# Forget-gate logits from one weight tile that holds both halves of its columns

## The edit

The forget tile gets the form of the "g" tile. Its high half is still made for all 128 columns per k. VectorE subtracts 32 columns per k and writes the low half into columns 32 to 63 of the same wh tile, where the weights are zero. `slot_gates` runs on it with width 128: per k one product of all 128 columns with HH and one of 32 columns with HL, 16 for 24. Rows 0 to 31 of the bank then hold high by high and high by low, and rows 32 to 63 low by high. VectorE brings the whole bank to CT as before. Since its operands must lie on the same partitions, rows 32 to 43 are moved by a transfer to CT_LOW, rows 0 to 11 of the space that CB has later, and VectorE adds them. `slot_128` has no other user and goes. The changed lines are:

```diff
+    CT_LOW = at("CT_LOW", [12, T], C0 + 26)
...
-        def slot_gates(tag, u, xh, xl, n, b, hi=nothing, lo=nothing):
+        def slot_gates(tag, u, xh, xl, n, b, hi=nothing, lo=nothing, width=64):
...
-                mm(bank[b][0:64, 0:n], w[:, k, 0:64], xh[:, k, 0:n], k == 0, False)
+                mm(bank[b][0:width, 0:n], w[:, k, 0:width], xh[:, k, 0:n], k == 0, False)
                 pe.wait_ge(lo(k))
                 i = mm(bank[b][0:32, 0:n], w[:, k, 0:32], xl[:, k, 0:n], False, k == 7)
...
-        slot_128("forget", feed.take(), HH, HL, T, 4, lambda k: done("h", "x0", k), lambda k: done("l", "x0", k))
+        slot_gates("forget", feed.take(), HH, HL, T, 4, lambda k: done("h", "x0", k), lambda k: done("l", "x0", k), 128)
...
+            elif PLAN[i][0] == "f":
+                w = gate_columns(u)
+                dve.wait_ge(done("high", u))
+                tt(w[:, :, 32:64], gate_rows(i), w[:, :, 0:32].bitcast(F32), ALU.subtract).then_inc(*by_dve("low", u))
+                by_dve.also("raw free", i)
...
-        feed.unit()
         dve.wait_ge(done("unit", "forget", 0), done("scale", "x0"))
         tt(CT[:, :], bank[4], R[:, :], ALU.mult).then_inc(*by_dve("kept", "forget", 0))
+        feed.unit()
+        dve.wait_ge(done("logits low"), done("kept", "forget", 0))
+        tt(CT[0:12, :], CT[0:12, :], CT_LOW[:, :], ALU.add).then_inc(*by_dve("logits"))
...
-        act.wait_ge(done("kept", "forget", 0))
+        act.wait_ge(done("logits"))
...
-        units(12)
+        units(3)
+        sp.wait_ge(done("kept", "forget", 0))
+        dma(CT_LOW[:, :], CT[32:44, :]).then_inc(*low_in("logits low"))
+        units(9)
```

More of the change, by code:

```diff
@@ L282, in build @@
         signal(n + "_in", 16) for n in ("cst", "rot", "filter", "del", "dft", "cx", "gk", "masks", "idft", "cb"))
-    rows_in, stored, stored_too = signal("rows_in", 16), signal("stored", 16), signal("stored_too", 16)
+    low_in, rows_in, stored, stored_too = signal("low_in", 16), signal("rows_in", 16), signal("stored", 16), signal("stored_too", 16)
     x_out = [signal("x_out%d" % i, 16) for i in range(4)]
```

## What the kernel has to compute

```python
h = rmsnorm(x, norm_g[i])
proj = h @ fox_w_in[j]                     # 12 of its columns are f_logit
log_f = jax.nn.log_sigmoid(f_logit + b_f)
c = jnp.cumsum(log_f, axis=1).transpose(0, 2, 1)
s = jnp.einsum('bhqd,bhkd->bhqk', qi, k) * scale
s = s + ci[..., None] - c[:, :, None, :]   # then causal mask and softmax
```

## The kernel as it stood

| | us |
|---|---|
| median of 3 runs | 1593.58 (1593.38 to 1594.43) |
| span of the profiled execution | 1591.6 |
| the median less this span | 1.98 |
| TensorE busy | 1582.3, 99% of the span |
| VectorE busy | 994.1, 62% |
| ScalarE busy | 761.6, 48% |
| GpSimd busy | 603.8, 38% |
| chain of work that ended last | TensorE 92%, VectorE 5%, ScalarE 1% |
| mean granted clock of TensorE | 0.999 of full speed |

### One profiled run, no edit

How to read it: one execution, slowest core, us unless ns; L and a number is a source line. 1 busy time by engine, 2 the same in 40 slices (tenths; PEclk the granted TensorE clock), 3 DMA queues, 4 the chain that set the end, 5 groups by cost and what they waited for, 6 DMA issues and landing times.

```text
span 1591.6 us, 21844 instructions
## 1 busy us (share of the span) xinstructions
PE 1582.3 (99%) x8856; PEld 1360.9 (86%) x8856; DVE 994.1 (62%) x1477; ACT 761.6 (48%) x1143; POOL 603.8 (38%) x301
## 2 busy tenths in 40 slices
PE   9999999999999999999999999999999999999998
PEld 7888898889888888888888777889888789999997
DVE  7888867676765365455553767782356785555554
ACT  7533443343432334555556465424435645555554
POOL 1003112221245334455556333453223225555552
PEclk9999999999999999999999999999999999999999
DMA  6554434343466423233333332132112233232321
GB/s 245 172 172 147 142 117 140 113 132 126 128 214 213 149 70 117 95 106 106 104 96 137 126 120 66 53 107 83 40 54 67 80 106 107 93 106 93 106 93 54
DMA packets 54413, 182.95 MB, mean 115 GB/s; under 512 B 6556, under 2 KB 7196, under 8 KB 53928
## 3 DMA queue, kind: packets, MB, share of 16 engines
q1 hardware_dynamic: 54024, 181.02, 34.6%
q10 hardware_dynamic: 288, 0.52, 0.1%
HBM read 174.42 MB, written 3.96 MB: 112 GB/s over the span
## 4 chain that ended last, share of the span: by engine, by line
PE 92%; DVE 5%; ACT 1%; issue 1%; DMA 0%; SPq 0%; POOL 0%; DVEq 0%; ACTq 0%
PE banks L468 90%; PE banks L471 2%; DVE ACC L1300 1%; DVE wl L1264 1%; DMA maskf<-cst_dram 0%; DVE TM L1858 0%; DVE X L1233 0%; DVE HL L1233 0%; ACT T L2205 0%; DVE XW L2105 0%; ACT wh L2208 0%; ACT HH L2205 0%; DVE banks L1233 0%; DVE TM L1868 0%; ACT FHI L2208 0%
## 5 line engine op out<-in xcount | busy, mean ns | idle before, releaser
L2858 POOL TENSOR_TENSOR wl<-raw,wh 128x1024 fp32r<-128x1024 f32 x139 | 346.8, 2498 | 388.1 <-ACT wh L2208 388.0
L468 PE MATMUL banks<-HH,wh 128*128 128x512 f32 (+2 forms) x944 | 362.2, 386 | 1.3 <-ACT HH L2205 1.0
L468 PE MATMUL banks<-HL,wh 128*128 128x512 f32 (+2 forms) x944 | 353.1, 380 | 0.1
L2208 ACT ACTIVATE wh<-raw 128x1024 fp32r<-128x1024 f32 x246 | 257.3, 1051 | 188.6 <-PE banks L468 184.6
L468 PE MATMUL banks<-HH,wl 128*128 128x512 f32 (+1 forms) x936 | 251.4, 380 | 0.5 <-DVE wl L1264 0.5
L468 PEld LDWEIGHTS banks<-HH,wh 128*128 128x128 f32 (+1 forms) x944 | 177.2, 188 | 38.5 <-issue 2.6
L468 PEld LDWEIGHTS banks<-HL,wh 128*128 128x128 f32 (+1 forms) x944 | 176.6, 188 | 35.5 <-DVE HL L1233 1.7
L468 PEld LDWEIGHTS banks<-HH,wl 128*128 128x128 f32 x936 | 172.1, 188 | 35.8 <-issue 1.5
L468 PE MATMUL banks<-wh,HH 128*128 128x256 f32 x448 | 127.8, 285 | 0.0
L468 PE MATMUL banks<-wl,HH 128*128 128x256 f32 x448 | 126.7, 283 | 0.0
L468 PE MATMUL banks<-wh,HL 128*128 128x256 f32 x448 | 126.7, 283 | 0.0
(11 more groups left out here) (432 smaller groups left out, 3300.1 us busy)
## 6 DMA issues: line engine op xcount, KB each, us to landing
raw<-wst_dram SPq DMA_DIRECT2D x294, 512.0 KB, 3.4
X<-xT_dram SPq DMA_DIRECT2D x8, 512.0 KB, 6.1
CB<-sums_dram SPq DMA_DIRECT2D x12, 256.0 KB, 3.1
D<-dec_dram SPq DMA_DIRECT2D x12, 256.0 KB, 2.9
x_dram<-X SPq DMA_DIRECT2D x3, 512.0 KB, 6.4
QS<-QX SPq DMA_DIRECT2D x24, 64.0 KB, 2.6
KSw<-KX SPq DMA_DIRECT2D x24, 64.0 KB, 2.0
X<-x_dram SPq DMA_DIRECT2D x3, 512.0 KB, 4.6
```

The lines of the kernel that those rows point to most:

```text
L468: return pe.eng.matmul(dst, w, x, start=start, stop=stop, skip_group_check=True)
L2208: return eng.activation(dst, src, ACT.Copy)
L2858: tt(wl[:, q, :], raw[:, i % NRAW, :], wh[:, q, :].bitcast(F32), ALU.subtract).then_inc(*by_pool("low", u))
```

## Expected

What VectorE and ScalarE do ahead of TensorE's waits in the first 95 us sets the time. Span 1591.6 + 0.0 (part 1) + 3.75 (round trip) = 1595.35, with 1.98 around it 1597.3 us; range 1595.3 to 1598.9.

## Timing with the edit

About level: a run takes 0.29% more time than it did.

| | before | after |
|---|---|---|
| median of 8 runs, us | 1593.49 (1593.03 to 1594.84) | 1598.11 (1597.18 to 1599.70) |
| after over before | | 1.0029, 95% interval 1.0020 to 1.0038 |
| span of the profiled execution | 1591.6 | 1596.2 |
| own time of the profiled execution | | 1597.99 |

A forecast was written before the change was run, and what follows sets the result against it.

The forecast's parts named there:

- Part 1: First unit: eight products fewer start the next unit 0.5 us earlier, all lost waiting for tile 3's low half; 0.0 us.
- CT at 38.6, the transfer issued at 41.3: VectorE's copy-out ends at 38.6 us; SyncE sends the rows only at about 41.3, behind the load for tile 8.
- The transfer lands with the load ahead: SyncE's queue: CT_LOW lands with the load issued just ahead, at 45.2 us, 3.9 us after its issue.
- The rival of the quick transfer: The transfer overtakes the load or shares engines, landing at 43.3 to 44.6; loss 1.8 to 3.1 us; chance 0.27.
- 1.09 us absorbed by ScalarE's wait for TensorE: Ahead of tile 10's high half, ScalarE's idle time absorbs 1.09 of Abs's 5.10 us delay, leaving 4.0 us.
- A wait of 2.8 us at tile 11: TensorE wants tile 11's low half at 57.20 us but it ends at 59.95: a new wait of 2.8 us.
- Less 0.24 us at the Qt pair: At 83.33 us VectorE's 0.24 us of waiting for TensorE vanishes, so 3.76 of 4.0 us reach tile 19.
- The rival of the falling clock: TensorE's clock falls behind the new gap at tile 11: 5.2 us lost, 1598.8 us; chance 0.08.
- Its own price, 2.35 us of half-speed work: Clock rival: a 4.7 us slow stretch behind the gap holds 2.35 us of work; 2.8 + 2.35 = 5.2 us.
- The start from which the price was taken: Loads of Z from 1.65 to 5.49 us came 0.43 us apart against 0.23 later, read as half speed.
- The shift is kept to the end: From 94.8 us TensorE carries the lateness of some 3.7 us, the same in each later stage.
- the 1.98 that were taken from the median: The median of 1593.58 lies 1.98 us above the profiled span; added to the forecast span to give the forecast time.

The follow-up runs named there:

- number 2: Against the changed kernel: no transfer, no addition, the orders of before, low weights by high input left out of the logits; the sixteen products alone: 1593.40 us.
- Number 8: Copy of the ones moved behind the sum of squares: in the kernel before, 1593.39 us; in the changed kernel with the transfer ahead of both loads, 1592.80 us.
- numbers 4: Changed kernel with the transfer between the loads for tiles 7 and 8, the second load held back until the transfer has landed: 1595.96 us.
- number 5: Changed kernel with the transfer ahead of both loads and VectorE's addition ahead of the low halves of tiles 7 and 8: 1595.99 us.
- number 1: Changed kernel with the CT_LOW transfer moved up in SyncE's queue, ahead of the loads waiting for tiles 7 and 8: 1593.55 us.
- number 3: Changed kernel with the transfer between the two loads, behind tile 7's and ahead of tile 8's: 1595.97 us.
- number 7: Unaltered repeats on one chip: the changed kernel, 1598.23 us, and the changed kernel with twelve unread products ahead of tile 11, 1598.52 us.

## Review

### Why the prediction was right, and where it missed

The forecast was 1597.3 us, and 1598.11 was measured, within its range of 1595.3 to 1598.9 and on the side it named. Most of its steps held; two sizes and one step did not.

- **Part 1 is worth 0.0.** Right, by number 2 and by the waits at tile 3. The next unit started 0.36 us earlier in the changed kernel and 0.6 in number 2 (0.5 forecast). Number 8 supports the reason that was given, VectorE's restart with the constants: without it the median is 0.6 us lower.
- **CT at 38.6, the transfer issued at 41.3.** Right: 38.71 and 41.38.
- **The transfer lands with the load ahead.** The mechanism is right, and numbers 4 and 5 show it as the cause: 0.2 us behind the load in three kernels, 2.2 us in all without a load. The size was off by 0.45 us. The addition was to end at 45.95, so to start at 45.27, and 45.72 was measured: the load took 4.5 for 4.4 us and was issued 0.1 us later, the transfer ended 0.2 behind it and not with it. By the Trainium skill, "DMA: Bandwidth & Descriptors", section "Anatomy of one DMA — SWDGE (gpsimd) path", the fixed part of a transfer that GpSimd issues is about 2.0 us. This transfer was issued by SyncE; the 2.2 us of number 5 agree, and the 4.3 us measured behind a load are 2.3 us more. The rival of the quick transfer falls for the place that the change has, and is what number 1 makes of it.
- **1.09 us absorbed by ScalarE's wait for TensorE.** Right: 5.5 us at Abs, 4.3 at Tanh, so 1.2.
- **A wait of 2.8 us at tile 11.** Right in kind, and 2.93 in the row. The forecast counted from 57.20, though, and by that count it is 3.2 us; the 0.45 us over are those of the landing.
- **Less 0.24 us at the Qt pair.** This is the step that failed, together with the forecast that the clock stays. With the clock at 1.00 the pair has no wait and the step holds: by the forecast 97.20 - 45.27 = 51.93 us lie between the addition and tile 19, and 51.8 were measured. In the changed kernel TensorE ran at 0.50 for 3.4 us, was later than VectorE, and the pair waited 0.61 us. That makes 52.5. The rival of the falling clock had 0.08, and it is what happened, in both profiled executions of the changed kernel; by the mean granted clock it happened in seven of its first eight runs (0.997 or 0.998, against 1.000 in the one that took 1597.18 us, which is the forecast's time). Its own price, 2.35 us of half-speed work, was too much (3.4 us at 0.50 cost 1.7 us), and most of even that is hidden by VectorE's lateness. The start from which the price was taken is recorded at a granted clock of 1.00; only the spacing of its products spoke for half speed. The Trainium skill, "TensorE: Matmul & The Clock Gate", section "HAM oscillation — how this bites in real kernels", describes a low clock for the products behind a wait for data. Three of these profiles agree (gaps of 2.09, 2.93 and 2.99 us), and three do not (1.71, 1.88 and 3.09 us).
- **The shift is kept to the end.** Right: 4.76 us at tile 19's first product (94.80 to 99.56), 4.6 in the span.

The sum for the profiled execution closes: span 1595.35 forecast, + 0.45 for the landing, + 0.7 for the clock, - 0.13 for the stretch from the addition to tile 19, gives 1596.37, and 1596.2 was measured. The 0.17 us between them fit the shift, which is 4.76 us at tile 19 and 4.6 in the span. The 0.7 and the 0.13 are taken from the runs and not from the forecast, so the sum shows only that no other term is needed. Around the span lie 1.8 us, not the 1.98 that were taken from the median.

### What to carry to other kernels

A small transfer that a chain waits for should be issued ahead of the large loads of its queue. Here its own 2.2 us were hidden by two low halves; issued 2.5 us later, behind two loads, it cost 4.6 us. When products are taken away at the start, look for the chain beside them which sets the next wait: until that chain was freed they were worth nothing here, and afterwards 0.6 us of the 1.8 us that they take. And a new wait on TensorE may be followed by a stretch at 1.2 GHz, so its price has a second term that comes in some runs only.

### What was not expected of the hardware

- A gap of 2.1 to 3.0 us was followed by the low clock in three profiles, and gaps of 1.7, 1.9 and 3.1 us in three others were not. By the granted clock in slices of one us, the fall came 1.5, 0.9 and 0.2 us after the products had resumed, and lasted 3.4 us each time (the changed kernel twice, then number 3).
- A 24 KB transfer ended 0.2 us behind the 512 KB load ahead of it in three kernels, whether that load took 4.4, 4.5 or 4.8 us.
- Where VectorE's copy shows it, the arrival of the mask constants varied between 13.32 us (number 3) and 14.78 us (number 7); in the latter profile x was late as well, and the whole kernel 1.3 us behind the first profile of the same kernel at the addition.
- Twelve more products at 57 us came with a wait of 0.70 to 1.26 us for a KSw transfer ahead of 669 us, in three profiles of three. The cause is open.
